# HGRN2 level steps of a hybrid decoder trunk, moved by one step along the projection items

### What is the reference?

```python
def hgrn2_mixer(q_raw, f_raw, i_raw, lb, onorm_g):
    q = silu(q_raw) * DK ** -0.5
    f = lb + (1 - lb) * sigmoid(f_raw)
    log_f = log(maximum(f, LOG_FLOOR))
    k = (1 - lb) * sigmoid(-f_raw)
    v = i_raw
    # by chunks of time, S starts at 0; 4 heads of 128
    def step(S, inp):
        b = cumsum(gc)
        diff = b[t] - b[s]
        attn = einsum('td,sd,tsd->ts', qc, kc, exp(diff) where s <= t)
        o = attn @ vc + (qc * exp(b)) @ S
        S = exp(b_last) * S + (kc * exp(b_last - b)).T @ vc
        return S, o
    return rmsnorm(o, onorm_g)          # then * silu(gate)
# around it: p = h @ w_in[l]; a_q, a_f, a_i, a_g, ... = split(p)
```

### What does the change do?

The `hg_lv` steps move by one along the items of a head: steps 1 and 2 now stand behind item g, 3 and 4 behind the next f, 5 and 6 behind q, and 7 behind i, together with step 0 of the next head. `hg_pv` moves from i to g, `hg_out` from i to the f of the head after. The steps `hz` 1 and 2 stand in front of and between 5 and 6. Behind the last head the same shift uses one more `cq` item. Since the attention tile of a head now lives longer, four tiles get other places in the arena; no code of an engine changes.

```diff
     def hg_first(h):
 
-        return ([("hg_lv", h - 1, 4), ("hg_lv", h - 1, 5)],
-                [("hg_lv", h - 1, 6), ("hg_lv", h - 1, 7), ("hz", h, 1), ("hz", h, 2), ("hg_cross", h - 1)],
-                [("hz", h, 3), ("hg_pv", h - 1), ("hg_lv", h, 0), ("hg_lv", h, 1), ("hg_out", h - 1)],
-                [("hg_v", h), ("hg_lv", h, 2), ("hg_lv", h, 3)])
+        return ([("hg_lv", h - 1, 3), ("hg_lv", h - 1, 4), ("hg_out", h - 2)],
+                [("hz", h, 1), ("hg_lv", h - 1, 5), ("hz", h, 2), ("hg_lv", h - 1, 6)],
+                [("hz", h, 3), ("hg_lv", h - 1, 7), ("hg_cross", h - 1), ("hg_lv", h, 0)],
+                [("hg_v", h), ("hg_pv", h - 1), ("hg_lv", h, 1), ("hg_lv", h, 2)])
...
     item("cq", 3)
+    s += [t for t in hg_first(h)[2] if t[0] != "hz" and t[1] < h]
+    item("cq", 4)
     s += [("hg_pv", h - 1)]
-    item("cq", 4)
+    item("cq", 5)
     s += [("hg_out", h - 1)]
-    item("cq", 5)
     item("ckv", 0)
...
-        hg_at = (at("hg_at0", 20 * KB, [P, CH, SEQ]), at("hg_at1", 40 * KB, [P, CH, SEQ]))
-        hg_kd = at("hg_kd", 28 * KB, [P, 3 * P])
+        hg_at = (at("hg_at0", 20 * KB, [P, CH, SEQ]), at("hg_at1", 28 * KB, [P, CH, SEQ]))
+        hg_kd = at("hg_kd", 85 * KB, [P, 3 * P])
...
-        cq_raw, ckv_raw = at("cq_raw", 32 * KB, [P, CQT, SEQ]), at("ckv_raw", 44 * KB, [P, CKT, SEQ])
+        cq_raw, ckv_raw = at("cq_raw", 36 * KB, [P, CQT, SEQ]), at("ckv_raw", 79 * KB, [P, CKT, SEQ])
```

### What does the profiler show before the change?

One profiled execution on the slowest core, in us unless ns is written; L12 is line 12 of the kernel. 1 busy time (PEld: TensorE's weight loads), 2 busy tenths in 40 slices (PEclk: granted clock), 3 DMA queues, 4 the chain that ended last, 5 costly groups with the idle time before them and its releaser, 6 DMA issues.

```text
span 1428.9 us, 16609 instructions
## 1 busy us (share of the span) xinstructions
PE 1309.4 (92%) x5886; PEld 1030.2 (72%) x5886; DVE 761.0 (53%) x1174; ACT 640.0 (45%) x988; POOL 596.8 (42%) x756
## 2 busy tenths in 40 slices
PE   0399889999999999999979988999999999999996
PEld 0277777787777777788857777778877777778884
DVE  6877774724555425444347777572355542544433
ACT  1255554543554344344334555454355433434431
POOL 3243333555232434545534333355523243454551
PEclk9999999999999999999989999999999999999998
DMA  9121111344123323333222111134422333333321
GB/s 360 47 75 60 59 60 60 111 140 142 65 72 105 111 96 104 103 118 111 91 80 74 60 60 60 59 110 142 137 69 69 109 107 101 103 104 113 116 89 59
DMA packets 46018, 139.70 MB, mean 98 GB/s; under 512 B 5744, under 2 KB 5744, under 8 KB 45680
## 3 DMA queue, kind: packets, MB, share of 16 engines
q1 hardware_dynamic: 28656, 102.65, 21.5%
q10 hardware_dynamic: 17280, 35.99, 7.8%
HBM read 136.52 MB, written 2.10 MB: 97 GB/s over the span
## 4 chain that ended last, share of the span: by engine, by line
PE 73%; DVE 14%; ACT 7%; issue 3%; DMA 1%; POOL 1%; ACTq 0%; DVEq 0%
PE ps_st L659 20%; PE ps_st L661 19%; PE ps_st L660 19%; PE ps_o L681 4%; PE ps_s L751 2%; PE ps_s L775 1%; PE ps_s L706 1%; DVE pro_acc L1127 1%; PE ps_w L760 1%; PE ps_misc L676 1%; ACT w_hi L835 1%; DMA pro_w<-w_mod_first 1%; DVE hg_x L1336 1%; ACT gate_t L859 1%; DVE hg_at L1368 1%
## 5 line engine op out<-in xcount | busy, mean ns | idle before, releaser
L572 POOL TENSOR_TENSOR w_lo<-raw,w_hi 128x256 fp32r<-128x256 f32 x744 | 584.7, 818 | 782.4 <-ACT w_hi L835 782.4
L659 PE MATMUL ps_st<-h_hi,w_hi 128*128 128x512 f32 x1008 | 411.8, 409 | 0.9 <-POOL w_lo L572 0.9
L661 PE MATMUL ps_st<-h_hi,w_lo 128*128 128x512 f32 x1008 | 394.0, 391 | 0.0
L660 PE MATMUL ps_st<-h_lo,w_hi 128*128 128x512 f32 x1008 | 393.6, 390 | 0.0
L659 PEld LDWEIGHTS ps_st<-h_hi,w_hi 128*128 128x128 f32 x1008 | 189.8, 188 | 48.4 <-issue 5.9
L660 PEld LDWEIGHTS ps_st<-h_lo,w_hi 128*128 128x128 f32 x1008 | 189.9, 188 | 43.6 <-issue 6.2
L661 PEld LDWEIGHTS ps_st<-h_hi,w_lo 128*128 128x128 f32 x1008 | 189.5, 188 | 41.0
L835 ACT ACTIVATE w_hi<-raw 128x1024 fp32r<-128x1024 f32 x186 | 195.1, 1050 | 29.7 <-PE ps_st L661 29.7
L857 ACT ACTIVATE gate_t<-gate_x 128x512 f32<-128x512 f32 x80 | 50.6, 632 | 248.5 <-DVE gate_x L1186 248.5
L1186 DVE TENSOR_SCALAR gate_x<-ps_st 128x512 f32<-128x512 f32 x80 | 55.2, 690 | 189.5 <-PE ps_st L661 189.0
L1534 DVE SCALAR_TENSOR_TENSOR mod_acc<-mod_w,cond,mod_acc 128x512 f32<-128x512 f32 x84 | 74.4, 886 | 21.7 <-DMA mod_w<-w_mod 19.2
(11 more groups left out here) (233 smaller groups left out, 1987.1 us busy)
## 6 DMA issues: line engine op xcount, KB each, us to landing
raw<-w_stream SPq DMA_DIRECT2D x186, 512.0 KB, 3.4
mod_w<-w_mod ACTq DMA_DIRECT2D x96, 256.0 KB, 2.6
pro_w<-w_mod_first ACTq DMA_DIRECT2D x16, 512.0 KB, 12.8
x<-x_t SPq DMA_DIRECT2D x4, 512.0 KB, 10.8
ret_decay<-decay ACTq DMA_DIRECT2D x2, 1024.0 KB, 6.0
out_t<-o_t SPq DMA_DIRECT2D x8, 256.0 KB, 2.1
cs<-cst SPq DMA_DIRECT2D x1, 906.5 KB, 4.7
pos_i<-positions ACTq DMA_DIRECT2D x1, 256.0 KB, 8.3
```

Source lines behind the costliest of these rows:

```text
L572: ins = nc.gpsimd.tensor_tensor(w_lo[:, i % RING, r], raw[:, i % RING, r], w_hi[:, i % RING, r].bitcast(F32), ALU.subtract)
L659: nc.tensor.matmul(dst[0:m, :], wh, hi, start=(k == 0), stop=False)
L660: nc.tensor.matmul(dst[0:m, :], wh, lo, start=False, stop=False)
L661: last = nc.tensor.matmul(dst[0:m, :], wl, hi, start=False, stop=(k == nk - 1))
```

### How fast was the old version?

| | |
|---|---|
| time, median of 3 runs | 1429.96 us (1429.75 to 1431.94) |
| profiled execution: time, span | 1430.85 us, 1428.9 us |
| busy: PE, DVE, ACT, POOL | 1309.4, 761.0, 640.0, 596.8 us |
| share of the chain that ended last: PE, DVE, ACT | 73%, 14%, 7% |
| granted TensorE clock, mean | 0.99 |

### What did the forecast say?

In the HGRN2 heads neither TensorE nor VectorE was taken as bound throughout; TensorE's stalls for VectorE's operands counted. New stalls of 41 us against 34.4 made it about 6 us slower, 1436 us, range 1421 to 1448.

### Faster or slower?

New time over old: 1.0075, so slower.

The changed kernel takes 1438.54 us (median of 9 runs, 1435.20 to 1451.94) against 1430.18 us (9 runs, 1429.51 to 1433.71): 8.4 us slower by the medians and 10.7 us by the means (ratio on record 1.0075, 95% interval 1.004 to 1.011). The profiled execution took 1435.20 us with a span of 1433.3 us, 4.4 us more than the span before. It is the shortest of the nine, and the longer ones have lower mean granted clocks (0.985 at 1435.20 us, 0.975 at 1451.94 us). So the trace shows about half of the 8.4 us.

The account below looks back on a forecast made before the run.

Parts of the forecast that it names:

- Direction and time: Whole kernel: about 6 us slower, 1436 us; chances faster 0.28, same 0.14, slower 0.58.
- new stalls behind items q and i: HGRN2 heads: TensorE waits about 1.6 us for base operands and about 4.3 us for cross operands, about 5.9 a head.
- the old ones: HGRN2 heads before the change: TensorE waits 19.9 us for level operands and 14.5 us for cross operands, 34.4 us.
- The stall for the base operands: Item q: operands wait for the level-4 product, then two multiplies of 0.69 us and a hand-over, about 1.6 us.
- The chain up to the cross operands: VectorE and ScalarE ahead of the cross product: subtraction, root, normalisation and gate, scan, cross exponentials and operands, 10.7 us.
- What TensorE covers of it: One level product and item i hide some 6.4 us of the 10.7 us chain, leaving about 4.3 us open.
- The sum: HGRN2 heads, each layer three places of 5.9 us and one of 3: 41 us of stalls against 34.4.

### Why was the prediction right in its direction, and which steps were off?

The main cause: in the new order the output step of the head before (root, normalisation, gate; 4.1 us on ScalarE and VectorE) stands ahead of the present head's cross operands in the order in which VectorE works, and TensorE cannot pass the cross product without them. With that one step moved behind the cross operands, and all else of the change kept, the kernel took 1425.1 us instead of 1438.5, 0.5% less than the kernel before, and the wait for the cross operands went from 11.9 us to nothing. So the rest of the change was worth some 5 to 7 us of gain, and this placement cost some 13 us, with two falls of the clock that went with it (some 3.4 us of half clock). Where the clock stayed at 1.00 in both, from the third head's cross product to the last one's, 37.0 us became 33.8.

By the Trainium skill ("TensorE: Matmul & The Clock Gate", section "Architectural detail: the array is 16× 32×32, not 1× 128×128"), ScalarE and VectorE take their queues strictly in order. The traces agree, in the second head of layer 1 of the changed kernel: the cross exponentials were ready at 157.3 us, VectorE stood until the root came at 158.6 us, and it took up the cross operands only at 163.4 us, behind the output step and two steps of the next head.

**Direction and time.** Predicted: 1436 us, about 6 slower; measured: 8.4 us slower by the medians, 4.4 us by the spans of the two profiles. The places given, new stalls behind items q and i, with the output step ahead of the second, were right. That these stalls together would outgrow the old ones was not: they came to less, and half clock made up the rest (see the sum below).

**The stall for the base operands: place right, size and reason off.** The prediction gave 1.6 us, because these operands overwrite what the level-4 product reads and so must wait for that product. Measured: 2.26 us in the first three heads, and there VectorE does not wait for the product. That product starts at 152.29 us and takes 1.16; the base operands start at 154.36, right at the end of the second forget-gate step (`hg_k`, 153.84 plus 0.50), which stands between steps 5 and 6. Only behind the last head, where there is no such step, do they wait for the product (1.49 us). The step that failed is the count of what lies between the two level steps: the forget-gate step was left out.

**The chain up to the cross operands: right.** The prediction priced it at 10.7 us from the base operands on; it took 9.6 us (155.7 to 165.3). The difference is the cross operands themselves, 1.9 us (163.42 to 165.29) where the head that the prediction read had 3.0 (154.66 to 157.69).

**What TensorE covers of it: off, because of the clock.** The prediction let one product and item i cover 6.4 us and left 4.3 us open. Item i ran in part at half clock, product and item covered 8.2 us (155.71 to 163.96), and the open wait was 1.38 us. At full clock it would have been 3.0 us: that is what it became when TensorE was kept busy through the first stall (2.98 us) and item i ran at full clock.

**The sum: right by two errors that cancel.** Predicted waits of 41 us against 34.4; measured waits 31.0 us, fewer than before. The prediction put the clock at nothing, and the rest is half clock. Counted in steps of 1 us as one minus the granted clock, the changed kernel loses 10.2 us in six falls inside the HGRN2 heads, and the kernel before 1.7 us in one. Waits and clock together are 41.2 us against 36.1, a difference of 5.1 us, and the spans differ by 4.4. That the time came out near the forecast is luck: the waits were put 10 us too high, and the half clock that was left out is 10.2 us. Taking the falls away does not give the time back, though: with TensorE kept busy by ten idle matmuls in the stall ahead of item i the fall there was gone, but the wait behind it grew, the clock fell behind that wait, and the kernel took 1442.0 us; only the first pair of heads, without an output step there, gained, 1.57 us in the first layer. One head of that run has no fall at all and takes 38.20 us; the changed kernel's takes 38.22 us with its fall. And in a run of the old order of steps with four falls that the old trace lacks, the span rose by 0.5 us only. In the heads with an output step the cross operands come when the chain has made them, 19.2 us behind the start of item q, whether TensorE waits for them or spends the time at half clock.

**Excluded.** That steps 5 and 6 share an item is not the cost: apart, with the same chain ahead of the cross operands, they took 1446.8 us. The new places of the tiles are not either: alone they took 1431.6 us against 1431.9.

**Open.** The other executions of the changed kernel are longer as their mean clock is lower. One minus the mean clock, times the span, is 21.5 us in the traced execution, 24.4 us in the one of median time and 36.3 us in the longest (estimates, the clock is known to three digits), and their spans are 1433.3, 1436.6 and 1450.1 us: the time grows about as the half clock does. So these further stretches of half clock, other than those traced, seem not to be paid out of waits, and would be most of what the trace does not show of the 8.4 us; this rests on the sums alone. Where in the kernel they lie, and why they come in some executions only, stays open; with the output step moved, all four executions lay between 1421.9 and 1425.9 us.

### What carries over to other kernels?

When steps are spread evenly over items, count what stands ahead of each operand in the order of the engine that makes it, not how many steps an item has: a step that nobody waits for (here the output of an older head) belongs behind the operands that TensorE waits for next. Where waits shrink and the time still grows, put the granted clock beside the waits: here slow matmuls ahead of a wait were largely paid out of that wait, and the sum of both is what to compare (half clock inside a wait counts once). Filling a stall with idle matmuls gained time here only where no later wait was set by another engine.

### What did the runs show of the hardware?

After a stretch in which TensorE was busy for 1.74 of 4 us, item i ran at a granted clock of 0.50 for some 3 us (changed kernel, waits of 0.56 and 2.26 us). With the output step moved, TensorE waited longer at the same place (0.99 and 2.25 us), and the clock stayed at 1.00 in the second head of layer 1 while it fell in the third, at 191 us. So the same stall was followed by a fall in one head and not in another. The two levels seen are 0.50 and 1.00; a matmul of an item starts every 0.43 us at the lower and every 0.23 us at the upper. The Trainium skill ("TensorE: Matmul & The Clock Gate", section "What's actually happening") names two states, 1.2 and 2.4 GHz. The traces agree in the ratio: 0.50 to 1.00, and 0.43 us to 0.23 us from start to start.
